# Fetching 32 tokens' experts by index beside dense expert products for 256 tokens, with VectorE making the low weight halves of V

**Profile.** The page is one execution under the profiler, slowest core; times in us unless marked ns, Lnnn a source line. Parts: engine busy times, 40 slices in busy tenths (PEclk is TensorE's granted clock), DMA queues, the critical chain, the costliest instruction groups (busy, mean ns, idle before and its releaser), DMA issues. The chain is left out here.

```text
span 2646.7 us, 58832 instructions
## 1 busy us (share of the span) xinstructions
PE 2577.8 (97%) x19464; PEld 2567.0 (97%) x19464; DVE 1543.1 (58%) x3482; ACT 1443.9 (55%) x3000; POOL 1986.3 (75%) x1528
## 2 busy tenths in 40 slices
PE   7999999999999999999989999999999999999997
PEld 7899989999999999999989999999999999999997
DVE  7588333994578733333475873359936786333334
ACT  5764654444666544545547646444456665454544
POOL 6788777888655688888777877778885557888886
PEclk9999999999999999999999999999999999999999
DMA  5446554555433455555555565545553334555554
GB/s 182 140 153 181 156 182 140 165 166 162 128 116 117 133 164 165 184 164 163 159 151 158 159 173 169 168 142 161 166 160 118 119 116 140 165 166 182 163 165 147
DMA packets 126366, 410.69 MB, mean 155 GB/s; under 512 B 20160, under 2 KB 24640, under 8 KB 125504
## 3 DMA queue, kind: packets, MB, share of 16 engines
q1 hardware_dynamic: 125840, 406.06, 50.0%
q10 hardware_dynamic: 432, 3.54, 0.4%
HBM read 403.32 MB, written 6.22 MB: 155 GB/s over the span
## 5 line engine op out<-in xcount | busy, mean ns | idle before, releaser
L605 POOL TENSOR_TENSOR w_low<-raw,w_high 128x512 fp32r<-128x512 f32 x1498 | 1968.3, 1321 | 629.6 <-ACT w_high L913 431.7
L913 ACT ACTIVATE w_high<-raw 128x512 fp32r<-128x512 f32 x1298 | 815.5, 632 | 975.6 <-PE bank L681 530.1
L650 PE MATMUL bank<-xn_high,w_high 128*128 128x288 f32 x3392 | 941.3, 301 | 6.5 <-ACT w_high L913 3.4
L651 PE MATMUL bank<-xn_low,w_high 128*128 128x288 f32 x3392 | 930.7, 295 | 0.0
L650 PEld LDWEIGHTS bank<-xn_high,w_high 128*128 128x128 f32 x3392 | 639.5, 189 | 7.9 <-issue 6.2
L651 PEld LDWEIGHTS bank<-xn_low,w_high 128*128 128x128 f32 x3392 | 638.4, 188 | 0.2
L1630 DVE TENSOR_TENSOR c_lo<-acts,c_hi 128x288 fp32r<-128x288 f32 x256 | 306.7, 1200 | 491.1 <-ACT c_hi L1133 491.1
L651 PE MATMUL bank<-c_lo,w_high 128*128 128x288 f32 x1984 | 542.2, 296 | 0.0
L650 PE MATMUL bank<-c_hi,w_high 128*128 128x288 f32 x1984 | 541.5, 295 | 0.0
L681 PE MATMUL bank<-xn_high,w_low 128*128 128x288 f32 x2624 | 454.0, 295 | 0.1
L681 PEld LDWEIGHTS bank<-xn_high,w_low 128*128 128x128 f32 x2624 | 384.1, 188 | 1.4 <-POOL w_low L605 1.4
(11 more groups left out here) (258 smaller groups left out, 2733.6 us busy)
## 6 DMA issues: line engine op xcount, KB each, us to landing
raw<-w_u SPq DMA_DIRECT2D x256, 512.0 KB, 3.5
raw<-w_v SPq DMA_DIRECT2D x256, 512.0 KB, 3.5
raw<-w_in_t SPq DMA_DIRECT2D x136, 512.0 KB, 3.5
raw<-w_q SPq DMA_DIRECT2D x32, 512.0 KB, 3.5
raw<-w_ab SPq DMA_DIRECT2D x32, 256.0 KB, 3.2
raw<-w_c SPq DMA_DIRECT2D x16, 512.0 KB, 3.6
raw<-w_out_t SPq DMA_DIRECT2D x16, 512.0 KB, 3.8
raw<-w_first SPq DMA_DIRECT2D x12, 512.0 KB, 3.6
```

Source lines behind the costliest of these rows:

```text
L605: nc.gpsimd.tensor_tensor(w_low[slot][:, :, :], raw[s][:, 4 * half:4 * half + 4, :], w_high[slot][:, :, :].bitcast(F32), ALU.subtract)\
L650: nc.tensor.matmul(out, high, moving[0], start=start, stop=False)
L651: nc.tensor.matmul(out, high, moving[1], start=False, stop=False)
L913: A(w_high[2 * (s % 2) + half][:, :, :], raw[s][:, 4 * half:4 * half + 4, :], ACT.Copy)\
```

**Starting point.**

- median of 3 runs: 2649.72 us (2645.34 to 2652.76)
- span of the profiled execution: 2646.7 us, mean granted TensorE clock 0.993
- TensorE busy: 2577.8 us, 97%, 19,464 matmul records
- VectorE busy: 1543.1 us, 58%
- ScalarE busy: 1443.9 us, 55%
- GpSimd busy: 1986.3 us, 75%
- low halves on GpSimd (w_low, 128 x 512): 1498 instructions, mean 1321 ns
- high halves on ScalarE (w_high, 128 x 512): 1298 instructions, mean 632 ns
- low activations on VectorE (c_lo, 128 x 288): 256 instructions, mean 1200 ns
- DMA: 410.69 MB, 155 GB/s over the span

**Reference program.**

```python
q = (xb @ wq).reshape(blk, PEER_HEADS, 2, KEY_DIM)
s = jnp.einsum('thcd,hcnd->thcn', q, keys)
sv, si = lax.top_k(s, PEER_TOPK)
cand = (sv[:, :, 0, :, None] + sv[:, :, 1, None, :]).reshape(blk, PEER_HEADS, PEER_TOPK * PEER_TOPK)
best, pos = lax.top_k(cand, PEER_TOPK)
i1 = jnp.take_along_axis(si[:, :, 0], pos // PEER_TOPK, axis=-1)
i2 = jnp.take_along_axis(si[:, :, 1], pos % PEER_TOPK, axis=-1)
expert = i1 * N_KEYS + i2
gate = jax.nn.softmax(best, axis=-1)
h = jnp.einsum('thkd,td->thk', u_tab[expert], xb)
coef = gate * jax.nn.gelu(h)
return jnp.einsum('thk,thkd->td', coef, v_tab[expert])
```

**Modification.** The dense U and V products and the one-hot gates run for the 256 prompt tokens. The 32 sample tokens are handled as 128 rows: each token stands four times, each copy with two of the eight heads, so each row has 32 experts. Their route is a pass of its own on 128 rows. GpSimd issues 32 indirect DMAs of 128 rows of 4 KB from U, into four buffers, between the low halves of the gated tiles, and 32 from V during the V stage. VectorE makes the dot products with U rows and sums the weighted V rows in PSUM; TensorE adds the four copies of a token and turns the result. Gating begins four groups earlier, at U group 15, in 16 groups with one batch of four tokens per tile. Gelu results of gated tiles stay in their PSUM bank until VectorE multiplies them. In V, VectorE and not GpSimd makes the low weight halves. Two V chunks share one PSUM bank; key scores go through two banks and not four.

```diff
...
 NEG = -3.0e38
+EXPERTS = NKEYS * NKEYS
+NS = NB * TS
+SPREAD = P // NS
+SLOTS = HK // SPREAD
+SHEADS = HEADS // SPREAD
+BUFFERS = 4
+LANDINGS = 2 * SLOTS // BUFFERS
...
-UTAIL = 18
+UTAIL = 14
 UGATED = UTAIL + 1
-BATCHES = T // 4
-WGROUPS = 12
-GROUP_BATCHES = BATCHES // WGROUPS
+BATCHES = TP // 4
+WGROUPS = 16
...
 ULAST = UGATED + WGROUPS
...
                             load("U", g, s, w_u[layer, 4 * g + s])
+                    def load_v(g, s):
+                        sp.wait_ge(low_v_done, 2 * RING * g + (2 * s - 2 * RING + 2))
+                        sp.dma_start(raw[s][:, :, :], w_v[layer, 4 * g + s].rearrange("p (k m) -> p k m", k=KC))\
+                          .then_inc(landed[s], 16)
+                    for s in range(RING):
+                        load("V", 0, s, w_v[layer, s])
                     x_group = X_KEYS // RING + 2
-                    with sp.Fori(0, x_group + 1) as g:
-                        for s in range(RING):
-                            load("V", g, s, w_v[layer, 4 * g + s])
+                    with sp.Fori(1, x_group + 1) as g:
+                        for s in range(RING):
+                            load_v(g, s)
...
                     full_groups(FIRST["OUT"], 7)
...
+                    def gather(i, table):
+                        if i >= BUFFERS:
+                            pool.wait_ge(rows_used, i - BUFFERS + 1)
+                        nc.gpsimd.indirect_dma_start(
+                            out=rows[i % BUFFERS], out_offset=None, in_=table,
+                            in_offset=bass.IndirectOffsetOnAxis(ap=expert[:, i % SLOTS:i % SLOTS + 1], axis=0))\
+                          .then_inc(rows_landed[i % BUFFERS], 16)
+                    pool.wait_ge(experts_found, 1)
+                    pool.wait_ge(x_spread, 1)
+                    pool.wait_ge(x_saved, 16)
+                    gather(0, u_rows)
+                    gather(1, u_rows)
+                    for g in range(UGATED, ULAST):
+                        for s in range(RING):
+                            low(group("U", g), s)
+                            i = 2 * (g - UGATED) + s
+                            if s > 1 and i < SLOTS:
+                                gather(i, u_rows)
+                    for s in range(RING):
+                        low(group("U", ULAST), s)
+                    for i in range(SLOTS, 2 * SLOTS):
+                        gather(i, v_rows)
                     next_low_parts(pool)
                 @block.tensor
                 def _(pe):
                     res = [bank[s][:, 0:T] for s in range(8)]
+                    u_res = [bank[s][:, 0:TP] for s in range(8)]
+                    x_high_u, x_low_u = xh[:, :, 0:TP], xl[:, :, 0:TP]
                     def product(out, high, low, moving, start, stop):
...
-                        pe.wait_ge(low_done, 2 * number(name, g, s) + (k0 // 4 + n))
+                        if name == "V":
+                            pe.wait_ge(low_v_done, 2 * RING * g + (2 * s + k0 // 4 + n))
+                        else:
+                            pe.wait_ge(low_done, 2 * number(name, g, s) + (k0 // 4 + n))
...
                             tile("WQ", g, s, res[s], "x")
-                    for s in range(RING):
-                        tile("U0", 0, s, res[s], "x")
+                    pe.wait_ge(x_widened, 1)
+                    for c in range(KC):
+                        last = nc.tensor.matmul(x_rows[:, c * P:(c + 1) * P], x_wide[:, c, :], ident[:, :], start=True, stop=True)
+                    last.then_inc(x_spread, 1)
+                    for s in range(RING):
+                        tile("U0", 0, s, u_res[s], "x")
                     pe.wait_ge(q_low_out, HC)
                     n = 0
                     for s in range(RING):
                         for _, wh, wl, count in halves("KEYS", 0, s):
                             low_ready("KEYS", 0, s, 0, count)
-                            for tt in range(TILES):
...
-                                    pe.wait_ge(scores_out, n - 3)
+                            for at in (0, P, TP - NS * s):
+                                if n >= 2:
+                                    pe.wait_ge(scores_out, n - 1)
                                 for c in range(4):
-                                    out = bank[4 + n % 4][:, c * P:(c + 1) * P]
-                                    qh = q_high[:, 4 * s + c, tt * P:(tt + 1) * P]
-                                    ql = q_low[:, 4 * s + c, tt * P:(tt + 1) * P]
+                                    out = bank[4 + n % 2][:, c * P:(c + 1) * P]
+                                    qh = q_high[:, 4 * s + c, at:at + P]
+                                    ql = q_low[:, 4 * s + c, at:at + P]
...
-                            r = TILE_ROWS[tt]
-                            last = nc.tensor.transpose(bank[4 + j][:, tt * P:tt * P + r], routed[0:r, tt, j, :],
-                                                       ident[0:r, 0:r])
+                            at = j % 2 * TP + tt * P
+                            last = nc.tensor.transpose(bank[4 + j // 2][:, at:at + P], routed[:, tt, j, :], ident[:, :])
                     last.then_inc(turned, 1)
...
-                    def gates_of(g, i):
...
+                    def gates_of(g, s):
...
+                        b = s % 2
+                        k = RING * g + (s - RING * UGATED)
                         pe.wait_ge(onehots, k + 1)
...
                     pe.wait_ge(turned_out, 1)
                     with pe.Fori(UGATED, ULAST) as g:
-                        i = 0
                         for s in range(RING):
                             pe.wait_ge(evacuated, RING * g + (EVAC["U"] + s - RING + 1))
+                            pe.wait_ge(tile_gated, RING * g + (s + 1 - RING * UGATED))
                             for k0, wh, wl, n in halves("U", g, s):
                                 for k in range(4):
-                                    two_highs(res[s], wh[:, k, :], (xh[:, k0 + k, :], xl[:, k0 + k, :]), k0 + k == 0)
+                                    two_highs(u_res[s], wh[:, k, :], (x_high_u[:, k0 + k, :], x_low_u[:, k0 + k, :]), k0 + k == 0)
                                 low_ready("U", g, s, k0, n)
                                 for k in range(4):
-                                    last = nc.tensor.matmul(res[s], wl[:, k, :], xh[:, k0 + k, :], start=False,
+                                    last = nc.tensor.matmul(u_res[s], wl[:, k, :], x_high_u[:, k0 + k, :], start=False,
                                                             stop=(k0 + k == KC - 1))
                                 last.then_inc(half_done, n)
-                                if (s, k0) not in BARE_HALVES:
-                                    gates_of(g, i)
-                                    i += 1
-                        assert i == GROUP_BATCHES
...
+                        return product(v_res[c], wh, wl, (c_high[:, slot, :], c_low[:, slot, :]), start, stop)
                     def v_group(g, first=False):
                         for s in range(RING):
                             pe.wait_ge(c_low_out, RING * g + (s + 1))
                             for c0, wh, wl, signal in halves("V", g, s):
...
-                                    pe.wait_ge(evacuated, EVAC["U"] + NKEYS)
                                 for c in range(c0, c0 + 4):
-                                    two_highs(bank[c_bank[c]][:, 0:T], wh[:, c - c0, :],
-                                              (c_high[:, s, :], c_low[:, s, :]), first and s == 0)
...
+                                    two_highs(v_res[c], wh[:, c - c0, :], (c_high[:, s, :], c_low[:, s, :]),
+                                              first and s == 0 and (c % 2 == 0 or c == KC - 1))
                                 low_ready("V", g, s, c0, signal)
                                 for c in range(c0, c0 + 4):
-                                    last = nc.tensor.matmul(bank[c_bank[c]][:, 0:T], wl[:, c - c0, :], c_high[:, s, :],
+                                    last = nc.tensor.matmul(v_res[c], wl[:, c - c0, :], c_high[:, s, :],
                                                             start=False, stop=False)
...
+                    pe.wait_ge(s_summed, 1)
+                    for c in range(KC):
+                        last = nc.tensor.matmul(s_out[:, c, :], s_total[:, c * P:(c + 1) * P], same_token[:, :], start=True, stop=True)
+                    last.then_inc(s_out_done, 1)
                     last_g = GROUPS["V"] - 1
...
                             step("U", g, s, acts[:, 4 * g + s, :], ACT.Gelu_apprx_tanh)
-                    act.wait_ge(selected, TILES)
+                    act.wait_ge(selected, TILES + 1)
                     A(routed[:, :, 2, :], routed[:, :, 2, :], ACT.Exp).then_inc(weighed, 1)
+                    A(s_gate[:, :, :], s_gate[:, :, :], ACT.Exp).then_inc(weighed, 1)
...
                     def keep_spread(k):
```

(178 more changed lines are left out.)

164 lines of the change are left out of this document (108 added, 56 removed).

**Estimate beforehand.** The prediction took TensorE to bound the part that changes, with VectorE as second limit in gated U tiles. Its terms were 2650 - 164 - 14 + 3 + 20 + 5 = 2500 us, with a range of 2468 to 2550 us.

**Outcome.** Change in run time: -7.2%.

The changed kernel takes 2459.35 us (median of 4 runs, 2453.89 to 2461.34), against 2651.09 us for the kernel before in the same comparison: a ratio of 0.9276 (95% interval 0.926 to 0.9291), about 192 us less.

A forecast was written before the change was run, and what follows sets the result against it.

The forecast's parts named there:

- the size of a column: U and V matmuls on TensorE: 32 of 288 columns less would save 13.3 ns each at the full 2.4 GHz.
- its main term: U and V in two layers: 12,288 matmuls without their 32 sample columns would save together 164 us.
- The second term: stalls: Gated U tiles: VectorE, at 3.65 us or more per tile, becomes the second limit; 0.15 us x 128 tiles = 20 us given back.
- the seams: An added cost of some 5 us at the seams, which the prediction does not locate further.
- the forecast's 0.88 us: Gated U tiles: TensorE's gate batch of 8 records at 110 ns each, part of its 3.74 us per tile.
- eight fewer gate batches per layer: Gates on TensorE: 72 batches become 64, 2 x 8 batches x 8 records x 110 ns = 14 us saved.
- 3 us of TensorE work for the sample rows: Transposing and summing the sample rows on TensorE would add some 3 us.
- Routing: Before the softmax sum: the 40.7 us wait shrinks, a sample pass of some 20 us replaces a third tile; should just fit.
- the 2.2 us that could hide: Gated U tiles: up to 2.2 us of each gather on GpSimd is hidden; no row shows a gather's cost.
- 2.2 us of VectorE work per tile: V: two subtractions, c_lo and every third tile a row sum, under TensorE's 2.9 us, so no stall.
- the move: V: GpSimd's two subtractions go to VectorE at about 0.7 us each, with no stall.

**Why the gain was larger than forecast.**

**The main cause.** The change makes the kernel faster because TensorE, which is busy 97% of the span in both kernels, streams 256 and not 288 columns in the 12,288 matmuls of U and V. With nothing else changed, these narrow products took the kernel from 2645.0 to 2449.9 us (ratio 0.9262, 0.9246 to 0.9278), as much as the whole change (2651.1 to 2459.4 us, ratio 0.9276, 0.926 to 0.9291). The rest of the change gives the 32 sample tokens their result without losing that.

**The step that failed: the size of a column.** The mechanism of the forecast was right, and its main term was too small. The forecast took 32 columns as 13.3 ns, the nominal 0.417 ns per column at a granted clock of 1.00, 164 us in all. But its own rows had 132.5 ns for 288 columns, 0.46 ns per column, which makes 14.7 ns and 181 us. In V the time per matmul went from 132.7 to 117.5 ns (394.3 to 349.1 us for 124 tiles), 15.2 ns less; in U, with only the columns cut, the 72.5 tiles from the first key score to the first gates took 27.8 us less (251.4 to 223.6), 16.0 ns per matmul. Together 6,144 x (15.2 + 16.0) ns = 192 us, 28 us over the forecast's term. With 272 columns V had 125.0 ns and the kernel a ratio of 0.9653, about half of the way, so the gain doesn't sit at one width. It isn't an even price per column either: the first 16 columns brought 7.7 ns per matmul in V and the next 16 brought 9.3.

By the Trainium skill, "TensorE: Matmul & The Clock Gate", section "Back-to-back issue gap", an isolated warm matmul has a gap of about N / 2.4 + 2.5 ns; that is an estimate of 122.5 ns at 288 columns and 109.2 at 256, with the same 13.3 ns between them. The Trainium skill gives this for a matmul by itself, and says in the same section that it is too high for a stream of wide ones. The traces don't agree: the streams of this case were slower than it and not faster, 132.7 and 117.5 ns in V.

**The second term: stalls.** The forecast took VectorE for the second limit in the gated U tiles, at 3.65 us per tile, and gave back 20 us for it, and 5 us more at the seams. A gated tile took 3.78 us; 24 matmuls at 117.0 ns (the pace of the U tiles ahead of the gates) and a gate batch at the forecast's 0.88 us are 3.69, so 0.09 us x 128 tiles = 12 us were given back and not 20. TensorE hardly waited: 1.1 us for one-hots in 230, with VectorE busy 3.34 us per tile. A dot took VectorE 2.41 us and not the 1.8 that the forecast had, but the one-hots are made two batches ahead. Without gathers, dots and row sums the gated stretch took 235.6 us and not 238.0 in layer 1, and the kernel a ratio of 0.9254 and not 0.9276, some 6 us with intervals that just overlap. The rest isn't shown to be VectorE's: with narrow products alone, which give VectorE no new work, the gated stretch also saved only 14.0 ns per matmul and not 16.0. At the seams little was lost, since TensorE's idle time over the whole span only went from 68.9 to 71.7 us.

**The account.** 192 us for columns and an estimated 14 us for eight fewer gate batches per layer, less 12 us in the gated tiles and an estimated 3 us of TensorE work for the sample rows, is 191 us; measured were 192. The 14 and the 3 are the forecast's prices, which no run took alone. So the forecast of 2500 us was too high by 28 us in the columns and 13 us in the stalls, which is the whole distance to 2459 us. The columns alone would have left it at 2472 us, still inside its range of 2468 to 2550 us; it took both to leave it.

**What was right.** Routing, VectorE's search for each token's experts, just fits before the gates: its slack before the softmax sum fell from 40.7 to 3.3 us. A gather held GpSimd for 0.95 us, under the 2.2 us that could hide. In V the forecast had 2.2 us of VectorE work per tile, and it was 2 x 0.69 + 0.42 + 1.28 / 3 = 2.23 us, with no wait of TensorE for it. This was partly luck: the 0.42 us is the low half of the activations, c_lo, which took 1.2 us in the kernel before. At that price VectorE would have needed 3.0 us per tile, more than TensorE, and the forecast gave no reason why c_lo should become faster.

**What the forecast did not see: why the low halves of V had to move.** It counted the move as harmless, not as needed. In the changed kernel with these subtractions back on GpSimd, beside the gathers of V rows, the time was 2538.7 us (ratio 0.9591), about 80 us more. An estimate from GpSimd's instructions, 2 x 1.29 + 1.14 / 3 = 2.96 us against TensorE's 2.81 us per tile, gave 29 us. In the trace GpSimd's work was even less, 2.87 us per tile. What makes up the rest is that GpSimd and VectorE hold each other up. The c_lo, with two SBUF operands and 0.41 us when free, took 2.87 us in the mean and up to 10.8 us, because it came through only when GpSimd left off subtracting, and TensorE waited for it. VectorE's row sums stood behind it, and GpSimd's gathers waited for the row sums, as these free their buffers (17.6 us in 200). With that GpSimd took 3.17 us per tile. Without gathers, dots and row sums the same placement cost nothing that can be told (ratio 0.9273 beside 0.9254, overlapping intervals; V 348.5 us in both): GpSimd then had 12.9 us idle in 200 and c_lo took 1.2 us.

The Trainium skill, "SBUF — State Buffer", section "SBUF: two separate sides", says that a VectorE instruction with two SBUF inputs and a GpSimd instruction that reads SBUF exclude each other, and that whichever starts first keeps the shared ports for the whole instruction. The traces agree that they exclude each other, and show more: the loser can be passed over many times. Beside two rows of six GpSimd subtractions of 1.26 us each, one c_lo took 6.3 us and another 8.4 us, and one that came while GpSimd issued a gather took 0.41 us.

**What stays open.** V's matmuls at 256 columns came every 115.7 ns in the kernel before with narrow products, every 117.3 to 117.5 ns in the changed kernel and its variants, and every 118.9 and 120.2 ns in the two layers of a variant with a PSUM bank for each output chunk, which had been meant to make them faster and made them slower (ratio 0.9288 beside 0.9254). It isn't the sharing of a bank, nor which engine makes the low halves, nor the fetched rows. The granted clock reads 1.00 in all. Some 10 us hang on it. Nor is it shown why 288 columns take 132.7 ns at that clock and not 120, or why the first 16 columns bring less than the next 16.

**What to carry to other kernels.**

Take what a narrower matmul brings from the measured pace of the same stage (its duration by its columns), not from the nominal clock: here that alone was 17 us of 164, and the runs brought another 11. When a change adds work to GpSimd, look at the gaps between its instructions and not only at its busy share: at 96% busy with gaps VectorE got through in 1.2 us, and beside subtractions without gaps it waited up to 10.8 us. Look also for a circle of waits: here a gather waited for a VectorE sum that stood behind an instruction held up by GpSimd. When an engine's load nears the pace of the bounding one, moving whole instructions to one that does them in half the time (1.29 to 0.69 us) also frees those that were held up beside them.

**What the runs showed of the hardware that was not expected.**

- A VectorE subtraction with two SBUF operands (256 columns) took 0.41 us alone, 1.2 us beside GpSimd subtractions with gaps, and up to 10.8 us beside gapless ones.
- Beside the same GpSimd subtractions, a VectorE instruction with one PSUM operand kept its time: the 896-element part of a dot took 1.08 us all 64 times, while the 128-element part with both operands in SBUF took 0.29 to 2.58 us.
- An indirect DMA of 128 rows of 4 KB held GpSimd for 0.95 us beside U tiles and 1.14 us in V (means of the changed kernel).
- Matmuls of 256 columns came every 115.7 to 120.2 ns at the same granted clock of 1.00, by the variant of the kernel.
